# A decoder layer on eight cores: two norm factors are read from PSUM, the first pool trees take turns, the first loads are re-queued, and every engine gets a new order

## The chip, the cores and the metric

One Trainium2 chip, eight cores, the same program on each with its own slice of the tokens; nothing passes between cores. The metric is the device time of one execution on the slowest core, in microseconds. The engines of a core are called PE (matrix products), DVE (vector), ACT (scalar, with function tables), POOL (the general-purpose engine) and SP (here a queue for loads and stores only).

## The reference

One layer of a hybrid decoder, over 16384 prompt tokens and 128 sequences of 8 sample tokens:

```
h   = RMSNorm(x);  [q | k | v | u] = h @ w_in
attention: 8 query heads, 2 kv heads, rotary, window 128, a learned sink per head
pooling:   trailing mean of u over 2 / 4 / 8 / 16 positions minus u, a 128x128 map per group, a scale
mix = concat(RMSNorm(attn), RMSNorm(pool)) @ w_out
x  += RMSNorm(mix)                                    (second norm of a layer)
x  += RMSNorm(relu(RMSNorm(x) @ w_up)^2 @ w_down)     (third norm, feed-forward, fourth norm)
x  += sigmoid(x @ w_ple_gate + b) * (p @ w_ple)
```

Width 1024, feed-forward width 4096. Besides x, the last keys, values and pooling inputs are returned. Each core has 16 prompt tiles of 128 tokens, a halo tile (the 128 tokens before its own, from which only keys, values and pooling inputs are needed), and one tile of sample tokens.

## The kernel before, in words

**Tiling.** Activations lie with channels on partitions and tokens along the row. The 18 tiles form six groups of three (`GT`): group 0 is the halo, the first prompt tile and the sample tile, groups 1 to 5 are prompt tiles. So rows are 384 tokens wide, and 256 in group 0 after the projections. A group goes through stages that are cut into pieces `(kind, g, i)`: `xs` squares of x (ACT) and their sum (`add_sq`, line 582: on DVE for group 0, on POOL after that), `xm` the sum over partitions, `xr` its root, `h` the scaled input, `q k u v` the projections, `qr kr` rotary, `ue ve` evictions, `pool` the trailing sums on DVE, `pmm pe` the map of the pooling, `qk ex mk` scores, exponentials and masks, `pv pd pl pn` the weighted values and their denominators, `ps pa` the squares of the attention's output, `cmP cmA cpr car ct` the norms before `w_out`, `out oe` the product with it and its eviction, `m2 mr m3` the second norm and the addition to x, `m4 m5 hr m6` the third, `up re down fe` the feed-forward, `dm fr x3` the fourth norm and its addition, `xb gate tn` the gate.

**A norm.** The squares of 8 channel blocks are added into one buffer. PE multiplies that by a matrix of ones into PSUM bank 7 (`stat_mm`, line 589), so that each partition has the sum of each token. ACT's `rstd` (line 828) reads the bank, takes the logarithm (line 829) and then the exponential (line 832), which gives the factor of each token, in an SBUF buffer: RX for `xr` and `mr`, RA, RP, and RF for `fr`. DVE multiplies each of the 8 blocks by its gain and by the factor in one instruction (lines 1225 for `m3`, 1250 for `x3`, 1231 for `m6`), and POOL adds the block to x or x to it (lines 1333 and 1337). All six sums use bank 7 one after another: `stat_free` (line 544) lets the next `stat_mm` start as soon as the logarithm has read the bank. RX serves two norms, so each of `xr` and `mr` waits until DVE has read the factor of the one before, and `fr` waits for the products of the `fr` before.

**The pool trees.** A trailing sum over 2, 4, 8 or 16 positions is 1 to 4 additions of shifted copies (`trailing`, from line 1017: 2, 3, ... instructions, each of which waits for the one before), between the buffers sA and sB. In group 0 each of the four channel groups has a tree for the prompt, two 16-column instructions for the first positions, and then a tree for the sample tokens, in the same two buffers.

**Order.** `PLAN` gives every piece a number, and `order()` sorts the pieces by it into `ORDER`. Each engine walks `ORDER` and issues its own pieces, so each engine's program is fixed, in that order. All waiting is on semaphores.

**Loads.** x of group 0 comes in two halves (`load_x0`): the first from SP, the second from ACT's queue. POOL's queue first brings the 11 blocks of `w_in` (float32, turned to bfloat16 on the way, line 1271; block 0 at once, the others after both halves of x), then the sample keys and values (ksT, vsT), then the first blocks of `w_out` and `w_up` into ring buffers (line 1277). SP loads the small constants, the pool map and scale, the sample pooling state `us` and x of group 1 right after its half of x. The blocks of `out`, `up` and `down` for group 0 are cast on their way into the ring by POOL's queue, stored back by SP as bfloat16 (line 1402), and fetched from there by the later groups (line 1364); the last two blocks of `w_down` and both of the gate are cast from memory to memory (`cm`, line 1297). Group 0's feed-forward lies among the stages of groups 1 and 2.

## Time and profile before

| | us |
|---|---|
| median of 3 runs (946.64, 947.47, 1065.89) | 947.47 |
| the profiled execution | 950.6 |
| its span, first to last instruction of its slowest core | 949.1 |
| PE busy in that span | 813.3 (86%) |
| DVE, ACT, POOL busy | 480.1, 403.8, 406.1 |

The profiled execution is 3.1 us above the median, and 1.5 us of it lie outside the span. The eight cores' spans are 938.7 to 949.1 us. The page of the profile lists the busy time of each engine, then a line of 40 equal slices for each; times of instructions are in ns where marked, all else in us. "L1225" is line 1225 of the kernel.

### The profile page before, as it was taken

How to read it: one execution, taken by the hardware profiler on the slowest of the kernel's cores; microseconds unless marked ns; L12 is line 12 of the kernel's file. 1: busy time of each engine (PE TensorE's matmuls, PEld its weight loads, DVE VectorE, ACT ScalarE, POOL GpSimd, SP SyncE). 2: the span in 40 equal slices, each digit the busy share in tenths (PEclk: the TensorE clock that was granted, in tenths of full speed). 3: DMA queues.
4: the chain of work that ended last, by engine and by line, in shares of the span. 5: the costliest groups of instructions: out<-in, count | busy, mean ns of one | idle time of the engine just before them, and what ended most of it. 6: DMA issues, size and time to landing. Idle time of an engine off the chain costs nothing.

```text
span 949.1 us, 17287 instructions; the slowest of 8 cores (938.7 to 949.1 us)
## 1 busy us (share of the span) xinstructions
PE 813.3 (86%) x5134; PEld 472.5 (50%) x5134; DVE 480.1 (51%) x883; ACT 403.8 (43%) x846; POOL 406.1 (43%) x464
## 2 busy tenths in 40 slices
PE   1737666897687999999899999999999999999976
PEld 0414324364355566545565545556545656666633
DVE  3766936586504856354656454666554360242052
ACT  3244245324533551556361556461556432243142
POOL 4053552355335650439550529560538153112265
PEclk9957859799989999999999999999999999999988
DMA  7999989999678683336653245751545755555672
GB/s 175 184 183 220 150 131 273 173 201 232 161 165 266 233 286 135 133 134 228 196 206 134 89 178 193 260 199 75 179 134 174 256 180 204 197 205 203 192 232 101
DMA packets 28185, 176.79 MB, mean 186 GB/s; under 512 B 4512, under 2 KB 5792, under 8 KB 9760
## 3 DMA queue, kind: packets, MB, share of 16 engines
q1 hardware_dynamic: 20368, 138.84, 42.7%
q0 software_dynamic: 7296, 35.98, 22.3%
q10 hardware_dynamic: 432, 0.86, 0.4%
q8 instruction: 46, 0.75, 0.3%
q14 instruction: 43, 0.35, 0.1%
HBM read 176.00 MB, written 32.90 MB: 220 GB/s over the span
## 4 chain that ended last, share of the span: by engine, by line
PE 63%; DVE 11%; issue 9%; DMA 6%; POOL 5%; ACT 5%; DVEq 0%; ACTq 0%; POOLq 0%; SPq 0%
PE ps L801 24%; PE ps L786 20%; PE ps L619 4%; PE ps L766 3%; DMA wi<-w_in 2%; PE ps L592 2%; PE ps L627 2%; DVE mixb L1225 2%; PE ps L680 2%; PE ps L812 2%; POOL ff L1337 1%; DMA xbuf<-xin 1%; PE ps L705 1%; POOL accP L582 1%; DVE sA L1031 1%
## 5 line engine op out<-in xcount | busy, mean ns | idle before, releaser
L801 PE MATMUL ps<-h1T,ring 128*128 128x384 bf16 (+1 forms) x1536 | 252.2, 322 | 5.8 <-DMA ring<-scr_dn 4.0
L786 PE MATMUL ps<-rot,ring 128*128 128x384 bf16 (+1 forms) x1440 | 231.4, 321 | 6.6 <-ACT hr L980 6.5
L801 PEld LDWEIGHTS ps<-h1T,ring 128*128 128x128 bf16 x1536 | 149.7, 99 | 105.1 <-issue 20.4
L786 PEld LDWEIGHTS ps<-rot,ring 128*128 128x128 bf16 x1440 | 140.7, 98 | 95.5 <-issue 12.7
L1245 DVE TENSOR_TENSOR h1T<-hr 128x384 bf16<-128x384 bf16 (+1 forms) x192 | 91.2, 487 | 113.8 <-ACT hr L980 113.0
L980 ACT ACTIVATE hr<-ps 128x384 bf16<-128x384 f32 (+1 forms) x192 | 89.0, 470 | 120.7 <-PE ps L786 85.5
L582 POOL TENSOR_TENSOR accP<-accP,sq 128x384 f32<-128x384 f32 (+1 forms) x102 | 100.0, 981 | 73.9 <-ACT sq L840 65.0
L582 POOL TENSOR_TENSOR accB<-accB,sq 128x384 f32<-128x384 f32 (+1 forms) x42 | 40.7, 968 | 208.1 <-ACT sq L840 207.7
L812 PE MATMUL ps<-rot,ring 128*128 128x384 bf16 (+1 forms) x384 | 70.5, 325 | 6.4 <-DVE th L1256 4.1
L766 PE MATMUL ps<-catT,ring 128*128 128x384 bf16 (+1 forms) x352 | 65.5, 345 | 9.7 <-DVE catT L1219 6.0
L1333 POOL TENSOR_TENSOR xbuf<-xbuf,mixb 128x384 f32<-128x384 f32 (+1 forms) x48 | 50.7, 1073 | 52.5 <-DVE mixb L1225 52.4
L619 PE MATMUL ps<-rot,wi 128*128 128x384 bf16 (+1 forms) x288 | 54.5, 339 | 9.9 <-DVE rot L1108 4.5
L1337 POOL TENSOR_TENSOR ff<-ff,xbuf 128x384 f32<-128x384 f32 (+1 forms) x40 | 43.5, 1108 | 45.2 <-DVE ff L1250 45.2
L1225 DVE SCALAR_TENSOR_TENSOR mixb<-mixb,gcol,RX 128x384 f32<-128x384 f32 (+1 forms) x48 | 46.3, 1000 | 26.8 <-ACT RX L832 26.8
L766 PEld LDWEIGHTS ps<-catT,ring 128*128 128x128 bf16 x352 | 36.8, 106 | 37.7 <-issue 19.5
L1256 DVE SCALAR_TENSOR_TENSOR th<-th,ps 128x384 f32<-128x384 f32 (+1 forms) x48 | 25.4, 531 | 59.1 <-ACT th L1012 58.8
L812 PEld LDWEIGHTS ps<-rot,ring 128*128 128x128 bf16 x384 | 37.3, 100 | 34.9 <-issue 15.7
L840 ACT ACTIVATE sq<-ps 128x384 f32<-128x384 f32 (+1 forms) x102 | 48.2, 474 | 12.2 <-PE ps L744 10.4
L1231 DVE SCALAR_TENSOR_TENSOR rot<-xbuf,gcol,RA 128x384 bf16<-128x384 f32 (+1 forms) x48 | 30.2, 688 | 44.9 <-ACT RA L832 44.9
L582 POOL TENSOR_TENSOR accX<-accX,sq 128x384 f32<-128x384 f32 x35 | 36.4, 1040 | 35.4 <-ACT sq L840 31.7
L925 ACT ACTIVATE PT<-ps 128x512 bf16<-128x512 f32 (+1 forms) x44 | 35.6, 809 | 36.8 <-PE ps L680 24.2
L619 PEld LDWEIGHTS ps<-rot,wi 128*128 128x128 bf16 x288 | 29.1, 101 | 34.7 <-issue 18.9
(150 smaller groups left out, 973.6 us busy)
## 6 DMA issues: line engine op xcount, KB each, us to landing
ring<-scr_dn SPq DMA_DIRECT2D x42, 1024.0 KB, 4.9
ring<-scr_up SPq DMA_DIRECT2D x40, 1024.0 KB, 5.4
ring<-scr_gate SPq DMA_DIRECT2D x12, 1024.0 KB, 5.8
ring<-scr_out SPq DMA_DIRECT2D x9, 1024.0 KB, 5.7
xbuf<-xin SPq DMA_DIRECT2D x5, 1536.0 KB, 9.1
ring<-w_down POOLq DMA_DIRECT2D x6, 1024.0 KB, 13.8
scr_dn<-ring SPq DMA_DIRECT2D x6, 1024.0 KB, 8.5
y<-ff POOLq DMA_DIRECT2D x16, 384.0 KB, 5.7
```

Source lines behind the costliest of these rows:

```text
L582: e.tensor_tensor(out=a[:, 0:n], in0=a[:, 0:n], in1=sq_of(ev)[:, 0:n], op=ALU.add).then_inc(s_acc.sem, 1)
L619: last = e.matmul(ps[:, pair + ab, 0:N - lo], lhsT=wi[:, a + ab, k, :], rhs=rot_of(g, N)[:, k, lo:N], start=(k == 0), stop=(k == 7))
L766: last = e.matmul(ps[:, 3 + i % 4, 0:M], lhsT=buf[:, (i % 4) * 1024 + k * 128:(i % 4) * 1024 + k * 128 + 128], rhs=v8(catT, M)[:, k, :], s ...
L786: last = e.matmul(ps[:, mlp_bank((kind, g, i)), 0:M], lhsT=buf[:, k * 512 + (i % 4) * 128:k * 512 + (i % 4) * 128 + 128], rhs=rot_of(g, M) ...
L801: last = e.matmul(ps[:, bank, 0:M], lhsT=buf[:, k * 128:(k + 1) * 128], rhs=h1T[:, k, 0:M], start=(k == 0), stop=(k == 31))
L812: last = e.matmul(ps[:, mlp_bank(("gate", g, i)), 0:M], lhsT=buf[:, (i % 4) * 1024 + k * 128:(i % 4) * 1024 + k * 128 + 128], rhs=rot_of(g ...
L840: e.activation(out=sq_of(ev)[:, 0:n], in_=src, func=AF.Square).then_inc(s_sq.sem, 1)
L980: e.activation(out=hr[n % 3][:, 0:M], in_=ps[:, mlp_bank(("up", g, i)), 0:M], func=AF.Relu).then_inc(s_relu.sem, 1)
L1225: e.scalar_tensor_tensor(out=v, in0=v, scalar=gcol[:, 24 + i:25 + i], in1=RX[:, 0:M], op0=ALU.mult, op1=ALU.mult).then_inc(s_mx.sem, 1)
L1245: e.tensor_tensor(out=h1T[:, i, 0:M], in0=h, in1=h, op=ALU.mult).then_inc(s_h1.sem, 1)
L1333: e.tensor_tensor(out=v, in0=v, in1=v8(mixb, M)[:, i, :], op=ALU.add).then_inc(s_x2.sem, 1)
L1337: e.tensor_tensor(out=v, in0=v, in1=x_real(g)[:, i, :], op=ALU.add).then_inc(s_x3.sem, 1)
```

## The change

Five edits.

1. `mr` and `fr` write the factor into PSUM bank 7, over the sum it came from, and `m3` and `x3` read it there. Bank 7 is then free for the next `stat_mm` only when the eighth product has read it. RF is gone, and RX serves `xr` alone.

```
         k, g = stat[n]
-        sig = dict(xm=s_xr, cmP=s_cpr, cmA=s_car, m2=s_mr, m5=s_hr, dm=s_fr)[k]
+        if k in ("m2", "dm"):
+            sig = s_mx if k == "m2" else s_fx
+            return sig, sig.at[g, 7]
+        sig = dict(xm=s_xr, cmP=s_cpr, cmA=s_car, m5=s_hr)[k]
         return sig, sig.at[g, "ln"]
...
-                        rstd(M, D, RX, s_mr, g)
+                        rstd(M, D, ps[:, 7], s_mr, g)
...
-                    if g:
-                        e.wait_ge(s_fx.sem, s_fx.at[g - 1, 7])
-                    rstd(M, D, RF, s_fr, g)
+                    rstd(M, D, ps[:, 7], s_fr, g)
...
-                    e.scalar_tensor_tensor(out=v, in0=v, scalar=gcol[:, 24 + i:25 + i], in1=RX[:, 0:M], op0=ALU.mult,
+                    e.scalar_tensor_tensor(out=v, in0=v, scalar=gcol[:, 24 + i:25 + i], in1=ps[:, 7, 0:M], op0=ALU.mult,
...
-                    e.scalar_tensor_tensor(out=v, in0=v, scalar=gcol[:, 32 + i:33 + i], in1=RF[:, 0:M], op0=ALU.mult,
+                    e.scalar_tensor_tensor(out=v, in0=v, scalar=gcol[:, 32 + i:33 + i], in1=ps[:, 7, 0:M], op0=ALU.mult,
```

2. `xr` waits only for the `h` pieces of the group before, `mr` and `fr` for no earlier reader.

```
-                    n = rx.index((kind, g))
-                    if n:
-                        pk, pg = rx[n - 1]
-                        if pk == "xr":
-                            e.wait_ge(s_h.sem, s_h.at[pg, 7])
-                        else:
-                            e.wait_ge(s_mx.sem, s_mx.at[pg, 7])
+                    if kind == "xr" and g:
+                        e.wait_ge(s_h.sem, s_h.at[g - 1, 7])
```

3. In group 0 the two trees of a channel group go in turns, the prompt's in new buffers pA and pB, so that each instruction waits for the one before the last.

```
+            def both_trees(g, c, U, size, wr):
+                a, b, sh, n = U, us[:, c], 1, 2 * c + 2
+                for st in range(c + 1):
+                    da = (pA, pB)[st % 2]
+                    db = (sA, sB)[st % 2][:, 0:368].rearrange("p (b t) -> p b t", b=16)
...
+                    if st:
+                        e.wait_ge(s_pool.sem, s_pool.at[g, c, 2 * st - 2])
+                    e.tensor_tensor(out=da[:, lo:size], in0=a[:, lo:size], in1=a[:, lo - sh:size - sh],
+                                    op=ALU.add).then_inc(s_pool.sem, 1)
...
+                    e.tensor_tensor(out=db[:, :, lo:23], in0=b[:, :, lo:23], in1=b[:, :, lo - sh:23 - sh],
+                                    op=ALU.add).then_inc(s_pool.sem, 1)
...
```

4. The second half of x of group 0 follows the first on SP's queue; blocks 1 to 10 of `w_in` wait for the first half only; `us`, the pool map, its scale and x of group 1 wait until block 7 of `w_in` has landed.

```
-            load_x0(e, 1)
...
                     e.wait_ge(d_x0[0].sem, 16)
-                    e.wait_ge(d_x0[1].sem, 16)
...
             load_x0(e, 0)
+            load_x0(e, 1)
             e.dma_start(out=gcol[:], in_=gcols[:, :]).then_inc(d_c["gcol"].sem, 16)
-            e.dma_start(out=sA_w, in_=pool_w[:, :]).then_inc(d_c["pw"].sem, 16)
-            e.dma_start(out=sB_w, in_=pool_scale.partition_broadcast(128)).then_inc(d_c["psc"].sem, 16)
...
+            e.wait_ge(d_wi[7].sem, 16)
             e.dma_start(out=us[:].rearrange("p c b t -> p (c b t)"), in_=sp_t[:, :]).then_inc(d_c["us"].sem, 16)
+            e.dma_start(out=sA_w, in_=pool_w[:, :]).then_inc(d_c["pw"].sem, 16)
+            e.dma_start(out=sB_w, in_=pool_scale.partition_broadcast(128)).then_inc(d_c["psc"].sem, 16)
             load_x(1)
```

5. All numbers of `PLAN` are new. The same 1698 pieces come in another order. On PE, with ranges of pieces, the places that differ most (before, then after):

```
cmA1 out1.0-4 xm2 out1.5 q2.0 out1.6-7 m21 q2.1 up0.16-22 k2      cmA1 xm2 out1.0-7 q2.0-1 m21 k2 up0.16-23
pmm0.0-3 cmP0 pv0.0-1                                             pmm0.0-3 pv0.0-1 cmP0
up3.0-31 ... m53 before down2.0                                   m53 after down2.2
down4.0-15 m55 down4.16-31                                        down4.0-23 m55 down4.24-31
```

On ACT: `ve0` comes before the exponentials of group 0; `xs2.0-7` all come before `car1` (before: 4 of them); `xb4.0-4` come after `fe5.7` (before: all of `xb4` ahead of `fe5.0`). On DVE: `m3` of group 0 keeps its place, `qr1.0-1 m30.0-7 kr1`. On DVE and POOL in the tail: `x35.0-5` all come before the first `tn4` (before: two of them, and then in turns); `x34` comes after `re5.31` (before: among `re5.16` to `re5.28`).

## Rows read from the trace of the kernel before

**Rows 1.** The windows view: length, busy (instructions) per engine, PEclk, DMA share, GB/s
```profile
0.00:300.00 300.00, 196.26 (x1354) 116.62 (x1355) 170.26 (x339) 117.12 (x261) 122.67 (x160) 0.85 0.93 192
300.00:904.00 604.00, 585.50 (x3620) 339.68 (x3618) 290.68 (x520) 271.38 (x558) 253.72 (x273) 1.00 0.54 186
904.00:949.10 45.10, 31.50 (x162) 16.23 (x162) 19.15 (x24) 15.26 (x27) 29.74 (x33) 0.87 0.44 154
```

**Rows 2.** What PE waited for, 0 to 300 us: in total, times, longest
```profile
PE ps L744 <- DVE ubuf L1175: 7.9, 2, 5.2
...
PE ps L801 <- DMA ring<-scr_dn: 4.0, 1, 4.0
```

**Rows 3.** The same from 300 us to the end
```profile
PE ps L592 <- POOL accB L582: 7.5, 4, 2.4
...
PE ps L812 <- DVE th L1256: 4.1, 9, 1.6
...
PE ps L786 <- ACT hr L980: 3.9, 3, 2.8
```

**Rows 4.** Costliest groups by shape: line, engine, operands, count | busy us, mean ns | idle
```profile
L1225 DVE SCALAR_TENSOR_TENSOR mixb<-mixb,gcol,RX 128x384 f32<-128x384 f32 x40 | 40.2, 1035 | 26.8 <-ACT RX L832 26.8
...
L1337 POOL TENSOR_TENSOR ff<-ff,xbuf 128x384 f32<-128x384 f32 x32 | 37.4, 1193 | 42.3 <-DVE ff L1250 42.3
...
L1343 POOL TENSOR_TENSOR ff<-ff,th 128x384 f32<-128x384 f32 x32 | 31.7, 1005 | 1.5 <-DVE th L1256 1.3
...
L1256 DVE SCALAR_TENSOR_TENSOR th<-th,ps 128x384 f32<-128x384 f32 x40 | 22.2, 554 | 55.6 <-ACT th L1012 55.3
...
L1256 DVE SCALAR_TENSOR_TENSOR th<-th,ps 128x256 f32<-128x256 f32 x8 | 3.3, 418 | 3.5 <-ACT th L1012 3.5
```

**Rows 5.** The timeline of the start: start us, length, engine, operation, idle before
```profile
15.43 5.29 POOL L1271 DMA_DIRECT2D wi<-w_in  x10 [13.08 <-DMA xbuf<-xin]
```

**Rows 6.** DMA issues at the start: queue, KB, us to landing
```profile
xbuf<-xin SPq DMA_DIRECT2D x1, 768.0 KB, 7.1
```

**Rows 7.** The timeline of the first pool trees on DVE, first and last row
```profile
41.66 0.30 DVE L1031 TENSOR_TENSOR sA<-ubuf 128x143 f32<-128x143 f32 x1
...
63.10 0.17 DVE L1175 COPY ubuf<-ubuf 128x16 f32<-128x16 f32 x1
```

**Rows 8.** The windows view, 42 to 60 us
```profile
42.00:60.00 18.00, 8.18 (x187) 5.58 (x187) 14.32 (x33) 7.93 (x18) 9.53 (x12) 0.71 1.02 170
```

**Rows 9.** The timeline around the second norm of group 0
```profile
99.83 6.07 DVE L1225 SCALAR_TENSOR_TENSOR mixb<-mixb,gcol,RX 128x256 f32<-128x256 f32 x8
...
107.90 4.27 PE L627 MATMUL ps<-rot,wi 128*128 128x384 bf16 x16 [4.34 <-DVE rt L1125]
```

**Rows 10.** The windows view, 150 to 215 us
```profile
150.00:180.00 30.00, 18.66 (x96) 9.86 (x95) 18.08 (x37) 15.56 (x36) 14.90 (x17) 0.87 0.98 222
180.00:215.00 35.00, 30.78 (x202) 20.34 (x203) 25.08 (x42) 10.08 (x25) 14.94 (x17) 0.91 0.99 196
```

**Rows 11.** The timeline of a second norm beside POOL, group 1
```profile
198.97 3.86 DVE L1225 SCALAR_TENSOR_TENSOR mixb<-mixb,gcol,RX 128x384 f32<-128x384 f32 x2
```

**Rows 12.** The first cast of w_down: its issue and landing, and the product that reads it
```profile
L1277 POOL DMA_DIRECT2D ring<-w_down x1: 570/570/570, 199.9 to 199.9; - x1
...
DMA to landing us min/median/max: 16.2/16.2/16.2
...
222.50 1.04 PE L801 MATMUL ps<-h1T,ring 128*128 128x256 bf16 x8
```

**Rows 13.** The timeline of a post-feed-forward norm, group 1
```profile
425.37 8.78 DVE L1250 SCALAR_TENSOR_TENSOR ff<-ff,gcol,RF 128x384 f32<-128x384 f32 x8 [0.33 <-ACT RF L832]
...
426.13 9.82 POOL L1337 TENSOR_TENSOR ff<-ff,xbuf 128x384 f32<-128x384 f32 x8 [3.35 <-DVE ff L1250]
```

**Rows 14.** The timeline of the tail
```profile
915.76 4.13 DVE L1250 SCALAR_TENSOR_TENSOR xbuf<-xbuf,gcol,RF 128x384 f32<-128x384 f32 x1
...
920.51 2.72 PE L812 MATMUL ps<-rot,ring 128*128 128x384 bf16 x8 [1.62 <-DVE th L1256]
```

More of the change, by code:

```diff
@@ L114 @@
-    ("k", 2, 0): (428.67, 0.0), ("kr", 2, 0): (434.57, 0.0), ("cmP", 2, 0): (509.85, 0.0), ("cpr", 2, 0): (505.7, 0.0),
-    ("cmA", 2, 0): (528.21, 0.0), ("car", 2, 0): (532.2, 0.0), ("m2", 2, 0): (552.17, 0.0),
[3 rows of a table removed]
-    ("pool", 2, 0): (449.19, 0.87), ("pmm", 2, 0): (497.14, 1.74), ("pe", 2, 0): (489.25, 0.19),
[4 rows of a table removed]
-    ("gate", 2, 0): (1291.86, 0.15), ("gate", 2, 1): (1303.98, 0.14), ("tn", 2, 0): (1315.85, 0.45),
[5 rows of a table removed]
-    ("down", 2, 1): (1188.31, 1.64), ("down", 2, 2): (1201.49, 0.95), ("down", 2, 3): (1214.88, 2.9),
@@ L171 @@
-    ("cmA", 5, 0): (1606.02, 0.0), ("car", 5, 0): (1618.17, 0.0), ("m2", 5, 0): (1742.73, 0.0),
[3 rows of a table removed]
-    ("pool", 5, 0): (1513.65, 2.6), ("pmm", 5, 0): (1535.21, 3.21), ("pe", 5, 0): (1538.41, 1.91),
[4 rows of a table removed]
-    ("gate", 5, 0): (2183.2, 0.96), ("gate", 5, 1): (2230.09, 0.89), ("tn", 5, 0): (2122.35, 0.7),
[5 rows of a table removed]
-    ("down", 5, 1): (1939.89, 0.25), ("down", 5, 2): (1967.3, 0.89), ("down", 5, 3): (1974.53, 1.28),
+    ("tab", 0, 0): (67.507, 0.0), ("xm", 0, 0): (178.315, 0.0), ("xr", 0, 0): (-232.372, 0.0),
+    ("v", 0, 0): (302.5, 0.0), ("ve", 0, 0): (100.025, 0.0), ("k", 0, 0): (298.578, 0.0), ("kr", 0, 0): (109.354, 0.0),
@@ new lines @@
+    ("cmP", 0, 0): (450.962, 0.0), ("cpr", 0, 0): (271.316, 0.0), ("cmA", 0, 0): (469.895, 0.0),
[14 rows of a table added]
+    ("re", 0, 1): (1052.062, 2.603), ("down", 0, 0): (1179.917, 2.595), ("down", 0, 1): (1207.581, 1.679),
+    ("down", 0, 2): (1224.341, 0.861), ("down", 0, 3): (1233.583, 0.08), ("esk", 0, 0): (249.886, 0.0),
+    ("pwp", 0, 0): (140.685, 0.0), ("wpl", 0, 0): (981.376, 0.0), ("wpp", 0, 0): (1319.913, 0.0),
+    ("so", 0, 0): (888.286, 0.0), ("old", 0, 0): (3411.597, 0.0), ("tbs", 0, 0): (-77.02, 0.0),
```

100 lines of the change are left out of this document (51 added, 49 removed), and 156 rows, old and new, of the table PLAN.

## The prediction

> **What bounds the kernel now.** I read the windows of the whole run first [rows 1]. PE is busy for 585.5 of the 604 us between 300 and 904 us, with a granted clock of 1.00: there it is the bound, and everything else can win at most the 18.5 us of idle time. Before 300 us PE is busy for 196.3 us only, so 103.7 us are idle, and the granted clock is 0.85 on average. The last 45.1 us hold 31.5 us of PE work at 0.87. So the change can take time at the two ends, and little between.
>
> Then the waits of PE. In the first part the waits are many and short: 7.9 us for pool trees, only 4.0 us for weights of the feed-forward [rows 2]. That is a chain of short operations from engine to engine, while the DMA engines are 0.93 busy [rows 1]: nearly full, without yet being waited for. From 300 us on PE waits 7.5 us for POOL's sums, 4.1 us for DVE's gate products, 3.9 us for ACT's relu [rows 3].
>
> Third, the groups by shape [rows 4]. L1225 reads block, gain and factor from SBUF: 1035 ns. L1256 is the same kind of instruction on the same 384 columns with its second tensor in PSUM: 554 ns. POOL's addition beside L1250 takes 1193 ns (L1337), beside L1256 1005 ns (L1343). Two engines slow each other down, and the pair with a PSUM operand does not. In the extreme two L1225 take 3.86 us [rows 11] and one L1250 takes 4.13 us [rows 14].
>
> The row shows a wait, not a lower rate. The Trainium skill, "SBUF — State Buffer", "Who interferes with whom", gives a rule for it: a DVE instruction with two SBUF inputs and a POOL instruction that reads SBUF exclude each other for their whole length, and one with a single SBUF input is free of it; by that rule, L1256 agrees. "VectorE: DVE Perf Modes", "The perf-mode tier table", speaks against a gain in rate: a PSUM operand never gives a faster mode. By it the instruction has no shorter length of its own, only the waits go.
>
> **The change, part by part.**
>
> *Start of the loads.* Blocks 1 to 10 of `w_in` were issued at 15.4 us, after 13.1 us of POOL waiting for x [rows 5]; the first half of x lands 7.1 us after an issue at about 1 us, so near 8.2 us [rows 6]. So they can start 7.2 us earlier, and x of group 1 and the pool state no longer compete until block 7 is in. The path gains between nothing (the rotary products on DVE, which this does not move, may be later than the weights) and 7.2 us. I take 3.5: PE is behind both in turns. The sequence on SP costs its five issues, hidden behind the loads. What was moved behind block 7 is read late: `us` by `ue0`, the pool map by DVE ahead of the first tree, x of group 1 after the attention of group 0. Their cover is about 10 us; if it goes, everything behind `ue0` slips by the difference.
>
> *Pool trees of group 0.* From 41.66 to 63.27 us they take 21.6 us [rows 7], and DVE is busy 14.32 of 18 us in there [rows 8], a fifth idle between dependent instructions: 21.6 x 3.7 / 18 = 4.4 us. Working in turns hides most of it; between 0 and 4.4 I take 3.5. PE waits for this tree for 5 us of the 7.9 [rows 2]. Together with the loads the trees end 7 us earlier, but the next thing late is soon there: ACT now evicts v before the exponentials, and squares of x of group 1, at the pace of POOL, stand ahead of `ps0`. At the first product with `w_out` I count **4.5 us** for both parts.
>
> *Factor in PSUM, group 0.* Eight L1225 of 256 columns take 6.07 us, and `kr1` is queued behind them on DVE; PE then waits 4.34 us for it [rows 9]. At 418 ns [rows 4] they take 3.4 us: **2.7 us**, all on the path. The exponential that writes PSUM has no row of before; I put it at zero, and at 0.1 us either way for 12 of them as bounds, since it is one short instruction on ACT ahead of eight.
>
> *Squares of group 2 ahead of `car1`, sum and both `q` in one piece.* In 150 to 215 us PE idles 11.3 + 4.2 = 15.5 us [rows 10], in many short waits around `out1`, `xm2`, `q2` and `m21`. The new order waits once, for eight sums on POOL at about 1.2 us (the addition and its hand-over), some 9.5 us, and then has `out1`, `q2` and `m21` without a gap: 15.5 - 9.5 = 6, less a us for the lower clock after that wait: **5 us**. Ends: nothing, and 9.
>
> *Second norm of group 1.* Two products took 3.86 us [rows 11] and the others beside POOL are slow too, with relu squares and `kr2` behind them. PE had other work then (4.2 us idle in 35 [rows 10]), so of an estimated 6 us of DVE time I count **2 us**, in the wait for `m51`. Ends 0 and 5.
>
> *What DMA takes back.* The first cast of `w_down` is issued at 199.9 us, lands 16.2 us later, at 216.1, and is read at 222.50: a slack of 6.4 us [rows 12]. The engines are 0.98 and 0.99 busy [rows 10]: bytes don't come earlier because PE does. PE would be there 14.2 us sooner (4.5 + 2.7 + 5 + 2), the casts some 5 (of the 7.2 us that the start can give, not all), and 6 are slack: **3 us back**, between 0 and 9. The 4.0 us wait for `w_down` [rows 2] stays.
>
> First part: 14.2 - 3 = 11.2 us.
>
> *Fourth norm, groups 1 to 3.* Eight L1250 and eight L1337 go in lock step, POOL ending after 9.82 us [rows 13]; with POOL free at 1.0 us each, 8.0: 1.8 us. The gate behind it is paced by POOL, so all of it arrives: 3 x 1.8 = **5.4 us**. *Second norm, groups 3 and 4*: the relu squares no longer queue behind five blocked L1225; of 3.9 us of waits [rows 3] I take **1.8**. Together 7.2 of the 18.5 us idle.
>
> *Bank 7.* It is held for the exponential and eight products, about 0.5 + 8 x 0.55 = 5 us longer, 12 times. In the new order every `m2` or `dm` has at least `k1`, four `u1` and `v1` on PE before the next sum, 88 matmuls, and mostly a whole feed-forward part: an estimated 10 us or more. I cost it at zero; without that cover it is up to 5 us each.
>
> *Tail.* The stalled L1250 and the 1.62 us of PE behind it, with a gate product that then takes 2.72 us [rows 14], go. Against that `xb4` now comes after `fe5`, so the first gate is 3 us late, and six additions of `x3` precede POOL's first `tn4`, which stops the third gate for some 3 us. POOL's total of 29.7 us [rows 1] falls by 1 to 2. I take **2.5 us**; ends -2 and +5.
>
> **Sum.** 11.2 + 7.2 + 2.5 = 20.9 us. The profiled execution took 950.6 us for a span of 949.1, which gives 929.7; the median is 3.1 lower, 947.5 - 20.9 = 926.6, in round numbers **927 us**, 2.2% faster.
>
> **The rivals.**
>
> *The early gain is not realised.* The DMA engines are 0.93 busy in the first 300 us [rows 1]. If they are the true pace there, all that remains is the 5 or so us they gain at the start, with 7.2 + 2.5: 14.7 us at most, 7.2 with no gain at either end: 933 to 940 us, middle 937. For it: the shares of 0.98. Against it: only 4.0 us of waits for weights. The Trainium skill, "DMA: Bandwidth & Descriptors", "Issuing engines are not separate DMA queues", says that transfers share the engines whoever issues them; by it the second half of x gains nothing by its queue, only by what is no longer beside it. Chance 0.32.
>
> *The operand brings nothing*, since POOL and its sums are the pace, and DVE waits elsewhere instead. Then 4.5 + 5 - 1 = 8.5 us are left: 939 us. Against it stands L1256 beside L1343. Chance 0.07.
>
> *Slower: bank 7.* If sums queue behind held factors on PE, at 5 us each, in front of all later products, five of the twelve cost 25 us and eat the 20.9; that is the point from which it decides. All twelve cost 60: 927 + 60 = 987 us; five give 927 + 25 = 952. Against it: the PE pieces between. Chance of ending over 2% slower 0.03, with another 0.03 of ending slightly slower.
>
> *More than forecast*: the ends of the terms added (9 + 5 instead of 5 + 2, tail 5, no DMA loss) reach 913. It is part of the forecast's case.
>
> **How the numbers follow.** A measurement of this kernel tells 2% (19 us) from no change: the bound is 928.5 us. Forecast case 0.55, its own range 914 to 934; that lies on both sides of the bound. Since the blocked pairs sit in many small waits that I have not counted, most of it goes below: 0.49 faster and 0.06 within. A tenth of the DMA rival reaches below 928.5 as well, 0.03, and 0.29 stays within, as do the 0.07 and the 0.03 of slightly slower. Faster by over 2%: 0.52. Within 2%: 0.45. Slower: 0.03. The range that leaves out 2 in 10 runs from 914 to 941.
>
> **What would show it.** In the changed kernel L1225's successor at 384 columns should have a mean below 0.6 us, and the largest below 1; POOL's additions beside the fourth norm 1.0 instead of 1.19 us. The `w_in` issues should start near 8.5 us, the trees of group 0 end near 56 us, and the product behind `kr1` should not wait 4 us. The first product with `w_down` should be near 211 us, and a wait for a cast of up to 3 us in front of it. No wait of a bank 7 matmul should end on an L1225 or L1250. PE's idle time before 300 us of the old time should fall by about 11. Wrong would be: DMA waits of over 8 us before 300 us, `ue0` waiting for `us`, a tail as long as before, or a granted clock under 1.00 between.

## The result: 952.9 us, slightly slower

The changed kernel takes **952.91 us** in the median (951.48 to 953.79), the one before, run beside it, 947.06; the ratio is 1.0053, with an interval of 1.0032 to 1.0073. The forecast was 927 us with a range of 914 to 941. Both are missed, by 26 and 12 us. Some executions of these kernels have a die at a lower clock and take up to 13% longer; ratios and means over the cores leave them out, the medians printed with each run don't (without them e7 has 935.8 us, e8 936.7, e14 937.6).

Profile after: the profiled execution took 953.8 us for a span of 952.2 us (core 0). First the windows view, which answers to [rows 1]: length, busy time per engine, granted clock, DMA share, GB/s.

```profile
0.00:300.00 300.00, 189.77 (x1321) 113.96 (x1322) 158.62 (x333) 118.56 (x258) 118.20 (x154) 0.81 0.87 186
300.00:904.00 604.00, 586.26 (x3630) 341.94 (x3628) 268.41 (x527) 267.11 (x551) 249.41 (x276) 0.99 0.53 187
904.00:952.20 48.20, 34.32 (x188) 17.69 (x186) 13.07 (x24) 19.18 (x37) 29.89 (x34) 0.90 0.58 172
```

PE is now idle for 110.2 us before 300 us, where I forecast 11 us less than the 103.7 of before, and the granted clock there fell from 0.85 to 0.81. Behind it PE is as full as before. DMA is less busy in the first part (0.87 instead of 0.93), so bytes alone are not what PE waits for.

What PE waited for from 0 to 300 us (answers to [rows 2]) names it:

```profile
PE ps L601 <- DVE accX L591: 19.2, 1, 19.2
PE ps L601 <- POOL accX L591: 17.4, 2, 9.7
PE ps L689 <- ACT PT L925: 12.5, 2, 11.6
PE ps L689 <- ACT PT L927: 12.2, 8, 5.8
PE ps L601 <- POOL accP L591: 9.3, 2, 8.9
PE ps L810 <- ACT accB L849: 4.9, 1, 4.9
...
PE ps L810 <- DMA ring<-w_down: 0.9, 1, 0.9
```

Two of these have no counterpart in the kernel before: one wait of 11.6 us for an exponential (9.9 to 12.0 on the eight cores; the longest of before is 3.3), and long waits for POOL's sums (9.7 and 8.9 us, each in one piece; before, the longest is 2.8). The first line, the wait for the first sum of x, was 18.6 us before. The cast weights of the feed-forward are little of it (0.9 us here, up to 3.7 on other cores).

The timeline leads back from the 11.6 us. Columns of this view: start, length, engine, operation, and in brackets the idle time before and who ended it.

```profile
7.32 5.33 POOL L1289 DMA_DIRECT2D wi<-w_in  x10 [4.97 <-DMA xbuf<-xin]
...
11.48 0.30 DVE L1071 TENSOR_SCALAR th<-th,invf_t 128x146 f32<-128x146 f32 x1 [11.48 <-DMA th<-pos]
...
28.73 0.33 SPq L1392 DMA_DIRECT2D us<-sp_t  x1
29.11 0.47 SPq L1393 DMA_DIRECT2D pwf<-pool_w  x1
29.62 0.65 SPq L1394 DMA_DIRECT2D psf<-pool_scale  x1
30.32 0.55 SPq L1375 DMA_DIRECT2D xbuf<-xin  x1
...
41.24 0.28 ACT L896 ACTIVATE us<-ps 128x128 f32<-128x128 f32 x1 [1.46 <-DMA us<-sp_t]
...
54.75 0.69 DVE L1125 TENSOR_TENSOR pw<-pwf,psf 128x512 bf16<-128x512 f32 x1 [13.29 <-DMA psf<-pool_scale]
...
55.60 0.69 ACT L925 ACTIVATE PT<-ps,hb 128x512 bf16<-128x512 f32 x1 [10.31 <-DVE bh L1126]
...
56.43 0.61 PE L689 MATMUL ps<-qT,kT 32*128 32x256 bf16 x4 [11.57 <-ACT PT L925]
```

The blocks of `w_in` are issued at 7.3 us, as forecast. But the scale of the pool map, 2 KB of values written to each of 128 partitions, is issued only at 29.6 us, behind the wait for block 7, and lands at 54.7 us, 25 us later. DVE stands 13.3 us in front of the product that needs it, and the trees are queued behind. And what I had not read in the code: `pwf` and `psf` lie in the memory of `PT`, the exponentials' tile, so that ACT can't write its first exponential before DVE has read the map. The whole attention of group 0 waits, not only the trees. How much of the loss each of the two waits makes, no run separates.

The operand did what was foreseen. Groups by shape, which answer to [rows 4] (busy us, mean ns | idle):

```profile
L1244 DVE SCALAR_TENSOR_TENSOR mixb<-mixb,gcol,ps 128x384 f32<-128x384 f32 x40 | 22.9, 606 | 27.5 <-ACT ps L841 27.5
...
L1269 DVE SCALAR_TENSOR_TENSOR ff<-ff,gcol,ps 128x384 f32<-128x384 f32 x32 | 17.1, 607 | 0.6 <-ACT ps L841 0.6
...
L1355 POOL TENSOR_TENSOR ff<-ff,xbuf 128x384 f32<-128x384 f32 x32 | 30.8, 997 | 51.6 <-DVE ff L1269 51.6
```

L1244 (L1225 before) went from 1035 to 606 ns, where below 600 was forecast, the addition on POOL from 1193 to 997 ns, where I had said 1.0 us. Here the trace agrees with the rule of the Trainium skill that the prediction quoted, "SBUF — State Buffer", "Who interferes with whom", and with its "VectorE: DVE Perf Modes", "The perf-mode tier table": the length falls to about that of L1256 in [rows 4] (554 ns), and not below it.

### The profile page after: what moved, and what is told of

It reads as the page before. It is cut to its first block, busy times and chain, and to the rows that moved or that the text cites. A ratio compares the mean times of both kernels' runs of the same rounds, so it can differ in the third digit from the quotient of the medians.

```text
span 952.2 us, 17264 instructions; the slowest of 8 cores (941.4 to 952.2 us)
## 1 busy us (share of the span) xinstructions
PE 810.4 (85%) x5134; PEld 473.6 (50%) x5134; DVE 440.1 (46%) x883; ACT 404.8 (43%) x846; POOL 397.5 (42%) x464
## 4 chain that ended last, share of the span: by engine, by line
PE 68%; DMA 7%; issue 7%; POOL 6%; DVE 6%; ACT 5%; ACTq 0%; POOLq 0%; DVEq 0%; SPq 0%
PE ps L810 24%; PE ps L795 23%; PE ps L775 4%; PE ps L628 4%; PE ps L821 3%; PE ps L601 3%; DMA psf<-pool_scale 3%; PE ps L636 2%; PE ps L689 2%; DMA wi<-w_in 2%; POOL accP L591 2%; POOL accX L591 1%; DMA ring<-scr_dn 1%; DMA ring<-w_down 1%; POOL ff L1361 1%
## 5 line engine op out<-in xcount | busy, mean ns | idle before, releaser
L1264 DVE TENSOR_TENSOR h1T<-hr 128x384 bf16<-128x384 bf16 (+1 forms) x192 | 96.5, 508 | 135.8 <-ACT hr L982 135.4
L1351 POOL TENSOR_TENSOR xbuf<-xbuf,mixb 128x384 f32<-128x384 f32 (+1 forms) x48 | 45.2, 968 | 63.4 <-DVE mixb L1244 63.4
L775 PE MATMUL ps<-catT,ring 128*128 128x384 bf16 (+1 forms) x352 | 62.3, 334 | 5.3 <-DMA ring<-scr_out 2.1
L1355 POOL TENSOR_TENSOR ff<-ff,xbuf 128x384 f32<-128x384 f32 (+1 forms) x40 | 37.1, 960 | 53.2 <-DVE ff L1269 53.2
L628 PE MATMUL ps<-rot,wi 128*128 128x384 bf16 (+1 forms) x288 | 52.2, 339 | 5.3 <-DVE rot L1138 3.3
L1250 DVE SCALAR_TENSOR_TENSOR rot<-xbuf,gcol,RA 128x384 bf16<-128x384 f32 (+1 forms) x48 | 34.1, 767 | 38.4 <-ACT RA L841 38.4
L849 ACT ACTIVATE sq<-xbuf 128x384 f32<-128x384 f32 (+1 forms) x84 | 41.4, 507 | 20.9 <-POOL accP L591 10.3
L689 PE MATMUL ps<-qT,kT 32*128 32x256 bf16 (+1 forms) x176 | 24.1, 353 | 25.5 <-ACT PT L925 12.5
```

What stands on the lines that cost most here:

```text
L628: last = e.matmul(ps[:, pair + ab, 0:N - lo], lhsT=wi[:, a + ab, k, :], rhs=rot_of(g, N)[:, k, lo:N], start=(k == 0), stop=(k == 7))
L689: last = e.matmul(o, lhsT=kv[rows, ab, slot * 128:slot * 128 + 128], rhs=qT[rows, ab::2, c:c + w], start=(ab == 0), stop=(ab == 1), tile_p ...
L775: last = e.matmul(ps[:, 3 + i % 4, 0:M], lhsT=buf[:, (i % 4) * 1024 + k * 128:(i % 4) * 1024 + k * 128 + 128], rhs=v8(catT, M)[:, k, :], s ...
L849: e.activation(out=sq_of(ev)[:, 0:n], in_=src, func=AF.Square).then_inc(s_sq.sem, 1)
L1264: e.tensor_tensor(out=h1T[:, i, 0:M], in0=h, in1=h, op=ALU.mult).then_inc(s_h1.sem, 1)
L1351: e.tensor_tensor(out=v, in0=v, in1=v8(mixb, M)[:, i, :], op=ALU.add).then_inc(s_x2.sem, 1)
```

## The experiments

The runs fall into four sets: e1 to e4; e5 to e8; e9 to e11; e12 to e15. Within a set every kernel was timed beside the one before, on one chip; the sets were on different chips. They gave for one and the same kernel ratios that differ by up to 0.0055, so what is 5 us or less is compared within a set.

Two instruments beside the ratios. One is the start of PE's column sums in bank 7, as medians over the eight cores of the profiled execution, and PE's idle time by stretch, likewise. One core is not enough: its span moves by up to 18.7 us between executions of one kernel (core 0 in e11, 918.2 to 936.9). And cmP of group 0 can be compared only between kernels of one order, since the new one puts two pieces of `pv` ahead of it; m2 of group 0 is free of that. The other, in the last column, is the mean span of all cores over all executions, less that of the kernel before in the same set. It repeats better than the slowest core: -12.0 for both e4 and e12, which are one kernel.

```
                     start, us           PE idle, us                       median   mean,
                cmP of 0   m2 of 1   0-60  60-150  150-215  215-300  >300  span     to before
before              65.6     190.5   35.1    29.8     15.4     19.7  33.5  943.2
after               78.0     197.1   38.3    34.7     16.2     21.1  30.7  947.9
e1 old loads        64.9     184.2   33.6    30.9     16.0     21.2  30.4  936.6     -8.0
e2 loads alone      79.1     205.2   39.7    39.0     15.1     19.8  38.5  961.1    +16.9
e3 map early        66.3     186.3   34.7    30.9     14.9     21.6  30.5  939.3     -5.5
e4 PSUM alone       65.3     186.1   35.0    29.0     14.8     18.8  29.7  931.8    -12.0
e12 PSUM alone      65.4     186.6   35.1    28.9     15.0     19.2  29.4  931.7    -12.0
e8 first half       64.5     185.9   35.0    28.3     13.7     20.5  29.3  930.8    -12.2
e5 plus turns       60.2     180.5   34.9    27.1     14.3     16.9  29.3  925.2    -17.1
e11 plus turns      61.7     187.2   35.0    27.4     16.2     19.7  29.3  933.2    -13.7
e13 plus turns      60.2     183.6   35.0    26.7     15.0     18.5  29.4  931.4    -13.3
e14 factor first    61.1     182.7   34.9    27.0     15.6     19.6  29.4  931.1    -13.0
e15 plus order      65.2     184.0   33.0    31.1     15.7     20.8  31.6  937.8     -6.8
e6 new head         64.2     184.0   32.7    30.6     13.0     18.8  29.5  929.4    -12.4
e7 new middle       60.5     178.5   34.6    27.6     20.3     15.1  30.6  929.2    -13.3
e10 one piece       60.6     182.3   34.4    27.3     19.7     18.8  29.0  928.5    -16.0
e9 new late part    60.5     186.1   34.9    27.5     14.4     18.7  27.0  927.9    -17.8
```

### The loads

**e1, the changed kernel with all loads as before:**

```diff
-            load_x0(e, 1)                         # SP
-            e.wait_ge(d_wi[7].sem, 16)            # ahead of us
+            e.dma_start(out=sA_w, in_=pool_w[:, :])...          # ahead of esk
+            e.dma_start(out=sB_w, in_=pool_scale...)...
+            load_x0(e, 1)                         # ACT's queue, behind pos
+                    e.wait_ge(d_x0[1].sem, 16)    # POOL, ahead of block 1 of w_in
```

> The changed kernel with the load order of before (second half of x on ACT's queue, w_in behind both halves, pool map, scale, pool state and x of group 1 at once). Theory A: the new load order lets the pool scale land at 54.7 us instead of 17 us; DVE waits 13.3 us for it ahead of the first pool tree, and the exponentials of group 0 wait for DVE; undoing the loads gives 12 to 14 us back: 939 to 941 us. Rival: the new order of the engines and the held bank cost the time, and a late start is absorbed later because the weight casts are the pace; then 950 to 953 us. In between, 943 to 949 us, both have a part.

Measured: 942.29 us, ratio 0.992 (0.990 to 0.994): a microsecond over theory A's range, far from the rival's. Against the changed kernel's 952.9 us and 1.0053, which were taken apart from this set, the new load order costs 10.6 us by the medians and 12.6 by the ratios; the rest of the change is 6.6 us faster than before, not 20.9.

**e2, the kernel before with the new load order alone** (the same edits backwards).

> The kernel before with the new load order alone. Theory A: 12 to 14 us slower than before, 959 to 961 us, with DVE waiting over 10 us for the pool scale. Rival (late start absorbed by casts): 947 to 950 us.

Measured: 965.99 us, ratio 1.019 (1.016 to 1.022): 17 us lost, more than either theory said. The map waits as in the changed kernel (first line), and so does the first exponential (second line; over the cores a median of 11.4 us, in the changed kernel 10.8):

```profile
56.43 0.69 DVE L1094 TENSOR_TENSOR pw<-pwf,psf 128x512 bf16<-128x512 f32 x1 [15.88 <-DMA psf<-pool_scale]
```

```profile
PE ps L680 <- ACT PT L922: 15.1, 2, 14.2
```

By the medians over the cores the loss is 13.5 us at cmP of group 0, 14.2 at m2 of group 2 and 17.1 at dm of group 0: it grows by 3 us at the first feed-forward, which the runs do not explain.

**e3, the changed kernel with only the two DMAs of the pool map and its scale moved ahead of the wait:**

```diff
+            e.dma_start(out=sA_w, in_=pool_w[:, :])...
+            e.dma_start(out=sB_w, in_=pool_scale...)...
             e.dma_start(out=esk[:], in_=sinks[:, :])...
```

> The changed kernel, with the pool map and its scale issued ahead of the wait for block 7 of w_in, where they stood before; everything else of the new load order stays. Theory A: all of the cost is in these two small loads, 938 to 940 us, a us or two below the version with the old loads if w_in early is worth something. Rival: the pool state and x of group 1 are late as well and cost on their own: 945 us or more.

Measured: 943.66 us, ratio 0.9945 (0.993 to 0.996). That lies between theory A (938 to 940) and its rival (945 or more). Two small DMAs hold all but 1.4 us of the cost (2.4 by the ratios). These 1.4 us are within the noise of two ratios, but they are there at the first sum already (20.5 us against 18.8 in e1, medians over the cores) and at cmP of group 0 (66.3 against 64.9), from these rows of e3:

```profile
12.66 0.37 DVE L1071 TENSOR_SCALAR th<-th,invf_t 128x146 f32<-128x146 f32 x1 [12.66 <-DMA th<-pos]
...
40.91 0.69 DVE L1125 TENSOR_TENSOR pw<-pwf,psf 128x512 bf16<-128x512 f32 x1
...
47.40 0.28 ACT L896 ACTIVATE us<-ps 128x128 f32<-128x128 f32 x1 [8.08 <-DMA us<-sp_t]
```

The map is there in time now. `pos` lands 2 to 3 us later than with the old order (DVE's first row of e1 is at 9.7 us), and DVE's table work stands ahead of its sum of x. And on this core ACT waits 8.1 us for `us`, the pool state that stayed behind block 7 (median over the cores 4.2 us, in e1 none): that much of the rival is true.

**e8, PSUM factors alone (e4) and one wait less**: `w_in` from block 1 on waits for the first half of x only.

```diff
                     e.wait_ge(d_x0[0].sem, 16)
-                    e.wait_ge(d_x0[1].sem, 16)
```

> The kernel with only the PSUM factors, where blocks 1 to 10 of w_in wait for the first half of x alone (7 us earlier); every other load stays where it was, the second half of x behind pos on ACT's queue and the small loads ahead on SP's. This is the early start of the loads by itself. My prediction gave the early start 3.5 us, between 0 and 7.2: then 934 to 935 us, ratio 0.985. Rival: bytes moved ahead of the second half of x and of the pool state delay those by as much, and the head is paced by them: no gain or 1 to 3 us lost at the head, 937 to 941 us, ratio 0.989 to 0.992.

Measured: 945.39 us, ratio 0.988 (0.985 to 0.992), beside 0.989 and 0.986 of the same kernel without it in other sets. The ratio alone can't exclude 3.5 us, its interval reaches 0.985. The mean over the cores can: -12.2 against -12.0 us twice. cmP of group 0 starts at 64.5 against 65.3 us, and nothing of it is left at the end. So the early start by itself was worth about 0, and the rival holds. The weights are waited for as before: PE's waits for `w_in` have a median over the cores of 1.0 us, in e4 1.1. They vanish (0 on all cores, 3.8 us in the kernel before) only in the changed kernel, e2 and e3, where the other loads are held back too, and there the first sum of x and `us` are later instead.

### The factor in PSUM

**e4, the kernel before with only the factors in PSUM** (second norm all groups, fourth norm groups 1 to 5; in the old order the factor of group 0's fourth norm stays in SBUF), with the old order, loads and trees.

```diff
-                        rstd(M, D, RX, s_mr, g)
+                        rstd(M, D, ps[:, 7], s_mr, g)
-                    rstd(M, D, RF, s_fr, g)
+                    rstd(M, D, ps[:, 7] if g else RF, s_fr, g)
```

> The kernel before, its loads and its order, with the two norm factors in PSUM bank 7 (the fourth norm of group 0 keeps its SBUF factor, because the old order would block there). By the terms of the prediction: 2.7 + 2 at the start, about 5 in the middle, 4 in the tail: 932 to 938 us. Rival 1, the operand brings little because POOL paces these stages: 942 to 947 us. Rival 2, the held bank stalls the next sum on PE: 948 us or more.

Measured: 938.29 us, ratio 0.989 (0.987 to 0.991): the forecast's 932 to 938 us, at its slow end.

**e12, the same kernel in the last set.**

> The kernel with only the PSUM factors again, as the base of this call: 938.3 us, ratio 0.989.

Measured: 936.74 us, ratio 0.986 (0.984 to 0.989). So the operand brings 10.6 and 13.4 us, on two chips, and 12.0 on both by the mean over the cores. The medians over the cores, e12 against before, place it: 4.7 us between m2 and m5 of group 0, 1.9 between m2 and m5 of group 1, 2.4 given back by m2 of group 2, then 4.2 in three fourth norms (1.5, 1.5, 1.1), 1.3 in the second norm of group 5, 1.9 in the tail.

### The trees in turns

**e5, e4 with the trees of group 0 in turns**, old order and loads:

```diff
+                    if samp:
+                        both_trees(g, i, U, size, wr)        # and tiles pA, pB
```

> The kernel with only the PSUM factors (old order, old loads), with the pool trees of group 0 in turns on top. My prediction counted 3.5 us for the trees, between 0 and 4.4; by it this is 3 to 4 us faster than that kernel: ratio about 0.985, 934.5 us. Rival: the trees are not what is late. In the traces so far the sum cmP of group 0 starts at 65.4 us with turns and new order and at 65.7 us without either, so turns give under 1 us: 938 us, ratio 0.989.

Measured: 931.71 us, ratio 0.983 (0.980 to 0.985). **e11, the same kernel in the next set:**

> The kernel with PSUM factors and turns in the old order with the old loads once more, as the base for the two others of this call: 931.7 us, ratio 0.9826 within its interval of 0.980 to 0.985.

Measured: 936.65 us, ratio 0.988 (0.986 to 0.990): outside the interval of e5. **e13, once more, beside e12:**

> PSUM factors and turns, old order and loads, beside the kernel without turns. Over the eight cores the sum cmP of group 0 starts at 60.1 and 61.7 us with turns (two runs) against 65.3 without. If all of it arrives, the ratio is 0.005 below that of the kernel without turns. Theory: the load of x of group 2 takes back 0 to 5 us of it, from execution to execution: 0.001 to 0.005 below, medians 933 to 937 us.

Measured: 936.76 us, ratio 0.986 (0.983 to 0.989), against 936.74 for e12. Side by side the turns bring 0.0 us, with some 3 us of noise on either ratio, and 1.3 by the mean over the cores. On the spot they bring more than forecast. First e12, then e13, in each two steps of a tree and the last copy of the trees:

```profile
47.35 0.31 DVE L1026 TENSOR_TENSOR sA<-ubuf 128x143 f32<-128x143 f32 x1
47.76 0.30 DVE L1026 TENSOR_TENSOR sB<-sA 128x141 f32<-128x141 f32 x1
...
66.29 0.17 DVE L1170 COPY ubuf<-ubuf 128x16 f32<-128x16 f32 x1
```

```profile
45.70 0.31 DVE L1044 TENSOR_TENSOR pA<-ubuf 128x143 f32<-128x143 f32 x1
45.92 0.52 DVE L1048 TENSOR_TENSOR sA<-us 128x352 f32<-128x352 f32 x1
...
55.57 0.17 DVE L1192 COPY ubuf<-ubuf 128x16 f32<-128x16 f32 x1
```

The trees begin at 44.63 and 44.10 us and end at 66.5 and 55.7: 21.8 against 11.6 us. The windows view of the two stretches (length, then PE, PEld, DVE, ACT, POOL busy, clock, DMA):

```profile
44.63:66.46 21.83, 8.42 (x188) 5.53 (x187) 17.49 (x42) 8.16 (x18) 9.84 (x12) 0.67 1.02 164
44.10:55.74 11.64, 6.83 (x121) 4.13 (x118) 11.03 (x42) 4.71 (x9) 3.07 (x4) 0.80 1.04 175
```

DVE's idle time falls from 4.3 to 0.6 us, which is what the prediction had bounded. The other 6.5 us are busy time of the same 42 instructions: as medians over the cores, the lengths of the 40 tree instructions add up to 17.3 us in e12 and 13.6 in e13, and 2.6 us of these overlap in e13. The shorter trees lie beside less work of POOL, 3.1 instead of 9.8 us. In the changed kernel POOL is busy for 10.6 us beside the trees, their lengths add up to 18.7 us, and the turns take 16.5 us. Here too the additions read both inputs from SBUF, as L1225 does; that POOL is the reason fits [rows 4], but no run tests it on the trees.

Of the 10 us 5.2 arrive at cmP of group 0, 3.0 at m2 of group 1 (183.6 against 186.6) and 0.7 at dm of group 0. One taker is seen in ACT's queue, here core 1 of e13:

```profile
145.82 0.63 ACT L937 ACTIVATE asq<-catT 128x512 f32<-128x512 bf16 x1 [1.02 <-DVE asum L1225]
...
151.33 0.52 ACT L846 ACTIVATE accX<-xbuf 128x384 f32<-128x384 f32 x1 [4.61 <-DMA xbuf<-xin]
...
153.53 0.58 ACT L835 ACTIVATE RA<-ps,eps_t 128x384 f32<-128x384 f32 x1
```

ACT comes to the first square of group 2 before its x has landed, and the factor `RA`, for which the products of the attention output wait, stands behind it. Over the cores this wait has a median of 2.7 us in e13 and 3.2 in e11, 0.0 in e5 and e12. Of three runs of the turns the fast one is that in which x landed in time.

**e14, e5 with `car1` ahead of the squares of group 2 in ACT's order.**

```diff
+ORDER.remove(("car", 1, 0))
+ORDER.insert(ORDER.index(("xs", 2, 0)), ("car", 1, 0))
```

> The kernel with turns, and the factor of the second half of the attention norm of group 1 (car1) on ACT ahead of the squares of x of group 2 instead of behind four of them. Theory (ACT's queue stops at a square whose x hasn't landed, with the factor behind it): PE's wait in front of the first product with w_out falls from 4 to 12 us to about 2, and the kernel is 2 to 4 us faster than the one with turns. Rival: x of group 2 is needed right behind anyway, so the same wait moves to the sum xm of group 2, which now starts later: within 1 us of the kernel with turns, or slower by up to 2.

Measured: 939.75 us, ratio 0.987 (0.984 to 0.991), against 0.986 for e13. The wait on the DMA is gone from seven of eight cores. PE waits 2.9 us for those products instead of 5.2 (medians over the cores), but 1.9 instead of 0.0 for the sum of group 2's x behind them; on the slowest core:

```profile
PE ps L600 <- POOL accX L590: 3.4, 1, 3.4
PE ps L774 <- DVE catT L1238: 2.9, 4, 1.6
```

The rival holds: x is needed right behind anyway. So it is not the place of the factor that takes the gain. That it is the landing of x is what is left, and it is not shown: no run brought x of group 2 earlier, and e9 below is fast with a median wait of 3.2 us.

### The order

**e15, e1 once more, beside e12 and e13.**

> The changed kernel with the old loads again (PSUM factors, turns, new order). Theory: the new order costs 4 to 7 us beside the kernel with turns in the same call: ratio 0.004 to 0.007 above it. My prediction counted the order as a gain of 5 us: ratio 0.005 below it.

Measured: 943.57 us, ratio 0.993 (0.991 to 0.996), 0.0069 above e13: the new order costs 6.8 us (6.5 by the mean over the cores) where I counted 5 of gain.

**e6, new order up to cmA of group 1, e7 new order from there to xm of group 3**, the old one for the rest, both with factors, turns and old loads:

```diff
+ORDER = joined((NEW, ("cmA", 1, 0)), (OLD, None))                                   # e6
+ORDER = joined((OLD, ("cmA", 1, 0)), (NEW, ("xm", 3, 0)), (OLD, None))              # e7
```

> PSUM factors, turns and old loads; the new order up to the sum cmA of group 1 (about 155 us), the old order for all that is left. Theory A: the new order costs in its middle (155 to 350 us), where the eight squares of group 2 all stand ahead of one sum and PE waits 12.7 us for it; then this kernel has the head's gain of the new order without the loss: 936 to 939 us, ratio 0.987 to 0.990. Rival: the cost is spread over the whole order, or sits in its end; then it is near the changed kernel with old loads, 941 to 943, ratio 0.992 or more.

> PSUM factors, turns and old loads; the old order up to the sum cmA of group 1, the new one from there to the sum xm of group 3 (about 155 to 350 us), the old one again behind it. Theory A (the new middle costs 4 to 7 us): 942 to 945 us, ratio 0.993 to 0.996. My prediction's term (squares ahead, sum and both q in one piece) said 5 us faster instead: 931 to 934 us. Rival to A: 937 to 940, the middle costs nothing and the loss of the new order is behind 350 us.

Measured: 937.35 us, 0.988 (0.985 to 0.991), and 937.21 us, 0.988 (0.985 to 0.990), beside 0.983 of e5 in that set. As written, theory A of e6 holds by its numbers (936 to 939), and for e7 the rival does. But by that base, on the same chip, each part costs 5 us (4.7 and 3.8 by the mean over the cores), while against the same base's 0.988 and 0.986 on the two other chips neither costs anything. Which is right stays open. On the spot the new head does cost: m2 of group 0 starts at 93.2 us in e6 and 90.3 in e5, at 94.8 in e15 and 91.0 in e13, so 3 to 4 of the 5 us that the turns had won are gone there. PE's waits, first e6 from 60 to 155 us, then e7 from 150 to 262:

```profile
PE ps L822 <- ACT PT L1061: 9.5, 4, 5.8
PE ps L734 <- POOL accX L724: 7.8, 1, 7.8
```

```profile
PE ps L734 <- POOL accX L724: 12.4, 1, 12.4
PE ps L734 <- POOL accP L724: 8.9, 1, 8.9
PE ps L943 <- ACT accB L982: 4.9, 1, 4.9
```

The wait of 7.8 us is for POOL's sum of group 1's squares. That of 5.8 us, for an exponential of group 1, stands on all eight cores of every kernel with the new head but on none with the old one, where the longest such wait is 2.1 us (3.3 with the factors in SBUF).

**e10, the part I had counted, by itself**: new order only from cmA to m2 of group 1.

> PSUM factors, turns and old loads with the old order, and the new order only from the sum cmA of group 1 to the sum m2 of group 1: the squares of group 2 ahead of car1, its sum and both q in one piece. This is my prediction's term of 5 us by itself: by it 927 us, ratio 0.977. Theory A: at m2 of group 1 the new middle stood where the old one does (181.5 against 181.1 us), and its loss came only behind it, from squares of the second product set behind pools and relu; then this kernel is even with the one with turns, 931 to 932.5, ratio 0.982 to 0.984. A third: what the one piece pushes back (squares of out, so0) makes m2 or what follows later, and it is slower, 934 to 937.

**e9, new order only from m2 of group 3 to dm of group 2:**

```diff
+ORDER = joined((OLD, ("cmA", 1, 0)), (NEW, ("wpl", 0, 0)), (OLD, None))            # e10
+ORDER = joined((OLD, ("m2", 3, 0)), (NEW, ("dm", 2, 0)), (OLD, None))             # e9
```

> PSUM factors, turns and old loads with the old order, and the new order only between the sum m2 of group 3 and the sum dm of group 2 (about 438 to 552 us). In the changed kernel with old loads that stretch takes 110.9 us and with the old order 114.0 us, but the next one (to the sum xm of group 5) 74.0 against 69.0. Theory A: PE is 0.98 to 1.00 busy there, so the new order only does other work first, and gives it back by 630 us: no change to the kernel with turns, 932 us, ratio 0.983, within 1.5 us. Rival: the three us are idle time of PE that the new order removes: 929 us, ratio 0.980.

Measured: e10 934.63 us, 0.986 (0.984 to 0.988); e9 933.61 us, 0.984 (0.983 to 0.985); their base e11 0.988. e10 is 2 us better than its base, not 5 (2.3 by the mean over the cores), and e9, which leaves that stretch alone, 3 to 4. For e10 theory A, even with its base, is nearest. For e9 it is the rival, by the difference to its base: PE's idle time from 445 to 560 us falls from 4.5 to 2.6 us, and the gain is kept to the end. In e10 PE's idle time from 150 to 215 us is *larger*, 19.7 against 16.2. What it waits for is one piece, as foreseen, but longer:

```profile
PE ps L734 <- POOL accX L724: 13.8, 1, 13.8
```

So the whole order costs 6.8 us, and no part tried costs as much alone. PE's idle time (e15 against e13) grows by 4.4 us in 60 to 150 us, 0.7 in the next stretch, 2.3 in 215 to 300 and 2.2 behind 300, and falls by 2.0 ahead of 60. One part no run had by itself: the new order behind dm of group 2. From 560 to 700 us PE idles 7.9 us in e15 (6.7 in e1, 6.8 in the changed kernel) and 3.8 in e13, and e15 falls from 0.2 us behind e13 at dm of group 2 to 7.2 at dm of group 3. The waits of e15 there:

```profile
PE ps L795 <- ACT hr L983: 2.7, 1, 2.7
PE ps L810 <- DMA ring<-scr_dn: 2.1, 1, 2.1
PE ps L775 <- ACT accP L849: 1.0, 1, 1.0
```

The first is the same on all cores, and 0.3 us in e13; the second has a median of 1.9 us against 0.0. So the loss is made up of the head, where the turns' gain goes, and of this stretch, less what the new late part wins. That is read from the traces; it was not tested by putting either back alone.

## Why the prediction was wrong

The 5.9 us by which the kernel became slower are made up so: factor in PSUM -10.6 and -13.4, turns 0.0, order +6.8, loads +10.6 (12.6 by the ratios). With -12 for the first that is 5.4 to 7.4. By the mean over the cores: -12.0, -1.3, +6.5 and +11.1, together +4.3, where 947.0 us of the changed kernel stand against 942.7 to 943.9 of the one before in the four sets. The time is by chance the 952 us that the prediction gave for five sums held up at bank 7; that did not happen. A cost of the load order was priced in none of its cases.

**The step that failed most: "Their cover is about 10 us; if it goes, everything behind `ue0` slips by the difference."** I had the three loads that moved, named the tree as the reader of the map, and then costed it at nothing. The wait for block 7 alone takes their issue to 29 us, in front of a tree at 41.66 [rows 7]; a cover of 10 to 12 us was compared with no landing time at all. [Rows 6] show 7.1 us for one DMA, and I let that stand for all; the same view of the kernel before has the scale too:

```profile
psf<-pool_scale SPq DMA_DIRECT2D x1, 256.0 KB, 14.5
```

With 14.5 us behind an issue at 29 the map is late already; it took 25 (row 29.62 to 54.75). Nor did I look for who else waits for the reader: the exponentials, through shared memory. The term was 0 and measured 9.2 us (952.9 against 943.7 of e3; 10.2 by the ratios).

**"Start of the loads": 3.5 taken, about 0 measured (e8).** The issue came at 7.3 us as foreseen, and with the whole edit PE's waits for `w_in` are gone. But the first wait at the head, 18 to 20 us for the first sum of x, grows by 1.7 us (e3), ACT waits for `us`, and together that costs 1.4 us. The Trainium skill, "DMA: Bandwidth & Descriptors", "Issuing engines are not separate DMA queues", quoted by the prediction for a rival, says that transfers issued by different engines interleave on the same DMA engines. The traces agree as far as they go: with more bytes issued early, `pos` on ACT's queue is there at 12.66 us instead of about 9.5.

**The DMA engines "nearly full, without yet being waited for".** The prediction counted 4.0 us of PE waits for loads before 300 us. The view behind [rows 2] has 11.4 us, with these besides the 4.0 for `w_down`:

```profile
PE ps L619 <- DMA wi<-w_in: 3.4, 4, 2.3
PE ps L766 <- DMA ring<-scr_out: 3.2, 1, 3.2
...
PE ps L627 <- DMA wi<-w_in: 0.8, 1, 0.8
```

**"Pool trees": 4.5 with the start, 5.2 at cmP, 0.0 at the end.** The idle share of DVE (a fifth, 4.4 us) was the right bound for the idle time, of which 3.7 went, and the wrong one for the trees: 10 us went, since the rows became shorter and overlap. That the next thing late is soon there, was right. In the old order it is the products that wait for `RA`, behind x of group 2; in the new one the squares of group 1 take part of it, as the prediction said (7.8 us in e6).

**"Factor in PSUM, group 0": 2.7 taken, 4.7 measured. "Second norm of group 1": 2 and 1.9.** Fourth norms of groups 1 to 3: 5.4 taken, 4.2 measured. Second norms of groups 3 and 4: 1.8 taken, none there, 1.3 in group 5. Tail: 2.5 taken, 1.9 measured in e12 (its old order), and no more with the new one: 42 us from dm of group 5 to the end in both. Together 14.4 taken, 10.6 and 13.4 measured. The mechanism was right, and the size of the whole nearly so; that of the parts only in some.

**"Squares of group 2 ahead of `car1`, sum and both `q` in one piece": 5 taken, 2 by itself (e10, with intervals that overlap its base's), and part of a loss of 6.8.** I put the one wait at 9.5 us; it is 9.7 in the changed kernel and 12.4 to 13.8 in e7 and e10. Where the 5 us should have come from, PE's small waits, others took their place, above all one of 8.9 us at m5 of group 1 that I had not looked for: its squares stand behind the relu squares and pools. I read what the new order does at one place and counted none of the other moves, of which those at the head and from 560 to 700 us cost something.

**"What DMA takes back": 3 through the casts of `w_down`.** Something does take back 2.4 us of the PSUM gain by m2 of group 2 and 4.5 of the turns' 5.2 by dm of group 0, so the size is near. That DMA does it is not shown: PE's waits for casts of `w_down` have medians over the cores of 2.8 us before, 3.3 in e12 and 2.4 in e13. **Bank 7** at zero was right: no sum in the changed kernel waits on L1244 or L1269, and in the old order, as in e12, one waits for 0.5 to 1.3 us on each core.

The signs that I had named split cleanly. L1244 (606 ns for below 600), POOL's addition and the issue of `w_in` came as described; the trees of the changed kernel ended at 71.9 us instead of 56 (at 55.7 in e13, with the map in time), the first product with `w_down` stood at 237.6 instead of 211, and PE's idle time before 300 us rose. Of those that were to tell against me two showed: `ue0` waited for `us` on all eight cores, for 0.5 to 3.2 us (1.46 in the timeline above), and, faintly, the granted clock between 300 and 904 us, 0.99. DMA waits of PE did not, since that sign looks one step back, and here the DMA stood two steps further, behind ACT and DVE. And the range ended at 941 us because the one mechanism that I gave on the slow side was bank 7. Two small slips in the sums changed nothing: the best ends added give 914.1 us, not 913, and a tenth of the DMA rival was put below 928.5 us although its range begins at 933.

Versions that beat both kernels: factors in PSUM in the old order with the old loads, with turns or without, 931.7 to 938.3 us (e4, e5, e11 to e13). With turns and the new order between m2 of group 3 and dm of group 2 it is 933.6 (e9), 3 to 4 us better than its base on the same chip; beyond that, which is best can't be told.

## To carry to other kernels

Moving a small load behind a wait is priced by its own landing time and by its first reader's queue, and the reader's tile has neighbours in memory: list who waits for that tile's space. Where DVE multiplies in SBUF beside POOL, try an operand in PSUM (here 1035 to 606 ns an instruction, and 12 us of 947). A chain shortened at one place can lose its gain at the next thing that doesn't move with it (here 5.2 us at cmP of group 0, about 1 at the end), so look for that first.

## What the runs showed of the hardware

The DMA that spreads the pool scale over 128 partitions took 25.0 us from issue to landing in the changed kernel, issued at 29.62 us with the DMA engines fully busy (share 1.02 from 29.6 to 54.75 us), and 14.5 us in the kernel before, issued at 2.46 us; the first half of x, 768 KB, took 7.1 [rows 6].

Two DVE instructions of which one depends on the other started 0.41 us apart at a length of 0.31; an independent one started 0.22 us behind the same instruction, before its end in the trace (45.70 and 45.92). The Trainium skill, "Perfetto Trace Analysis", "DVE / Act Engine Instruction (TENSOR_ADD, Activation, etc)", says that the length shown runs until the write is acknowledged, while the next instruction may begin earlier; by that the trace agrees. In this chain the overlap is worth 2.6 us beside 3.7 us less of idle time and 3.7 us of shorter rows.

One kernel gave ratios of 0.983, 0.988 and 0.986 on three chips, each with an interval of 0.003 or less to either side; whether the chip makes that difference or the execution, the runs do not show.
